# Conditioning matrices of the first stage in column halves, and the shift summed by TensorE

## What was changed

The two matrices are read in column halves (`PARTS = 2`), sc1 and sh1 slab by slab in turn, and the weights of q and k and the other two groups of row tiles are read between the halves. VectorE sums only the scale, 512 columns at a time; the shift is summed on TensorE as products of slab and conditioning column, 32 small products a half, and VectorE adds up eight columns of partial sums. With the first half of scale and shift known, inner blocks 0 to 3 of the first row group go through q and k; the order of the 16 blocks is `x_order`, and q and k of both row groups collect in four PSUM banks (`FIRST`). ScalarE writes both the rounded and the full shifted rows, VectorE does one subtraction. The ga product follows after all q and k. The building of the masks on VectorE (`masks()`) goes from the start to a place behind the last of the 16 blocks. The inner index is now split as (k p) in place of (p k) for x and w_in.

```diff
-                return [("q", 0), ("k", 0), ("ga", 0), ("q", 1), ("k", 1), ("ga", 1), ("a", 0), ("a", 1)]
+                return [("ga", 0), ("ga", 1), ("a", 0), ("a", 1)]
...
-    X_BANK = [2, 3, 4, 5, 6, 1, 2, 3, 4, 5, 6, 7, 2, 3, 4, 5]
-    X_AHEAD = 6
+    PARTS = 2
+    KP = KD // PARTS
+    x_order = [(g, k) for part in range(PARTS) for g in range(2) for k in range(KP * part, KP * part + KP)]
+    X_BANK = [4, 5, 6, 7] + [(4, 5, 6)[i % 3] for i in range(12)]
+    early_order = [(v, part, k) for part in range(PARTS) for k in range(KD) for v in range(2)]
+    AST_SLOTS = 16
...
             load_x(1)
-            load_early("sc1")
-            load_early("sh1")
+            load_early(0)
             load_chunk(0)
+            load_chunk(1)
             for g in range(2, NT // 2):
                 load_x(g)
-            for n in range(1, WSLOTS):
+            load_early(1)
+            for n in range(2, WSLOTS):
                 load_chunk(n)
...
+            def x_evac(i):
+                g, k = x_order[i]
+                act.wait_ge(xb_ready, i + 1)
+                gs, dst = GS1[:, k:k + 1], slice(g * HALF, (g + 1) * HALF)
+                A(HT[:, k, dst], XB[i], ACT.Identity, scale=gs, bias=SH1[:, k:k + 1])
+                A(HFULL[:, k, dst], XB[i], ACT.Identity, scale=gs, bias=SH1[:, k:k + 1]).then_inc(xh_ready, 1)
...
-            masks()
...
-                    V.scalar_tensor_tensor(out=HFULL[:, k, hs], in0=XB[i], scalar=GS1[:, k:k + 1],
-                                           in1=HT[:, k, hs].bitcast(F32), op0=ALU.mult,
-                                           op1=ALU.subtract).then_inc(xt_done, 1)
-                    v_.wait_ge(xt_done, i + 1)
-                    V.tensor_scalar(HL[:, k, hs], HFULL[:, k, hs], SH1[:, k:k + 1], None, ALU.add).then_inc(xl_ready, 1)
+                V.tensor_tensor(HL[:, k, hs], HFULL[:, k, hs], HT[:, k, hs].bitcast(F32), ALU.subtract).then_inc(xl_ready, 1)
...
-            early_slices(0, ACC, range(2, KD))
-            early_slices(1, ACCB, range(KD))
...
+            scale_slices(0, range(3, KD))
+            bias_columns()
+            columns(0)
+            lows(0, k_chunks(0))
+            for i in range(4):
+                x_low(i)
+            scale_slices(1, range(4))
             scale_rows(1)
+            scale_slices(1, range(4, KD))
+            columns(1)
+            for i in range(4, 16):
+                x_low(i)
             v_.wait_ge(wg_high, 1)
             V.tensor_tensor(WGS[:, :, RANK:2 * RANK], WGA[:], WGS[:, :, 0:RANK].bitcast(F32), ALU.subtract).then_inc(wg_low, 1)
-            x_low(1)
+            masks()
             v_.wait_ge(later_in, 16 * 7)
...
+            def shift_slices(part):
                 for k in range(KD):
+                    n = early_order.index((1, part, k))
+                    pe.wait_ge(slab_in[n % AST_SLOTS], 16 * (n // AST_SLOTS + 1))
+                    for b in range(KP):
+                        last = MM(SUM_SH[part][:, b, k:k + 1], AST[:, n % AST_SLOTS, b * P:(b + 1) * P], CA[:, k:k + 1],
+                                  start=True, stop=True)
+                    last.then_inc(sh_used, 1)
...
+            shift_slices(0)
+            for i in range(4):
+                x_transposes(i)
+            scale_sums(0)
+            for i in range(4):
+                first_block(i)
+            pe.wait_ge(xh_ready, 4)
+            shift_slices(1)
+            for i in range(4, 7):
+                x_transposes(i)
+            scale_sums(1)
+            for i in range(4, 8):
+                first_block(i)
+                x_transposes(i + 3)
+            for i in range(8, 13):
+                first_block(i)
+                x_transposes(i + 3)
+            for i in range(13, 16):
+                first_block(i)
```

More of the change, by code:

```diff
@@ L161, in layer_kernel @@
                  ("lg", 6), ("wo", 7, 1, 4, 8), ("x1T", 7), ("lg", 7), ("rank", 1), ("tab", 1)]
-    X_BANK = [2, 3, 4, 5, 6, 1, 2, 3, 4, 5, 6, 7, 2, 3, 4, 5]
-    X_AHEAD = 6
+    PARTS = 2
[4 more added lines that the diff above has]
+    AST_SLOTS = 16
+    first_products = [("q", 0), ("k", 0), ("q", 1), ("k", 1)]
     jobs += [(0,) + j for j in k_jobs(0)]
@@ L217, in layer_kernel @@
         C8 = at("C8", 206.625, [P, KD])
[L218 to L222, removed]
+        IOI = at("IOI", 199, [P, P], I32)
+        IOJ = at("IOJ", 199.5, [P, P], I32)
+        XOR = at("XOR", 202.25, [P, P], I32)
+        MT1 = at("MT1", 202.75, [P, P])
+        MT2 = at("MT2", 203.25, [P, P])
         WH = at("WH", 64, [P, WSLOTS, KD, P], F32R)
@@ L231, in layer_kernel @@
         GVH = at("GVH", 120, [P, NT, 2 * P])
-        AST = at("AST", 96, [P, 8, D])
+        AST = at("AST", 96, [P, AST_SLOTS, HALF])
+        BROW = at("BROW", 200, [3 * KD, P])
         XN = at("XN", 172, [P, 2, D])
@@ L385, in layer_kernel @@
         XB = [PS[:, b * HALF:(b + 1) * HALF] for b in X_BANK]
-        COL = [PS[:, b * HALF:b * HALF + KD] for b in (7, 0)]
+        BIAS = PS[:, 2 * HALF:2 * HALF + 3 * KD]
+        SUM_SC = [PS[:, b * HALF:b * HALF + KP] for b in (0, 7)]
+        SUM_SH = [PS[:, b * HALF + 64:b * HALF + 64 + KP * KD].rearrange("p (b k) -> p b k", b=KP) for b in (1, 7)]
+        FIRST = {(name, half): PS[:, b * HALF:(b + 1) * HALF] for b, (name, half) in enumerate(first_products)}
         SQ = PS[:, 2 * HALF:4 * HALF]
@@ L414, in layer_kernel @@
         x_in = [sem(f"x_in{i}") for i in range(NT // 2)]
-        c_in = sem("c_in")
         small_in = sem("small_in")
@@ L426, in layer_kernel @@
         br_in = sem("br_in")
-        slab_in = [sem(f"slab_in{i}") for i in range(8)]
+        slab_in = [sem(f"slab_in{i}") for i in range(AST_SLOTS)]
         ar_in = [sem(f"ar_in{i}") for i in range(2)]
         ar_used = sem("ar_used")
-        ast_used = sem("ast_used")
+        sc_used = sem("sc_used")
+        sh_used = sem("sh_used")
         w_raw = [sem(f"w_raw{i}") for i in range(WSLOTS)]
@@ L448, in layer_kernel @@
         rr_ready = sem("rr_ready")
-        rr_h = sem("rr_h")
         xr_ready = sem("xr_ready")
@@ L453, in layer_kernel @@
         xb_ready = sem("xb_ready")
-        xt_done = sem("xt_done")
+        first_ready = sem("first_ready")
+        first_free = sem("first_free")
         ca_ready = sem("ca_ready")
@@ L520, in layer_kernel @@
         ysum_ready = sem("ysum_ready")
-        yg_in = [sem(f"yg_in{t}") for t in range(NT)]
         x2_ready = sem("x2_ready")
@@ L530, in layer_kernel, with ada_slice @@
         out_rows = out.rearrange("a (t p) d -> p (a t) d", p=P)
-        win = w_in.rearrange("a (p k) n -> p (a k) n", k=KD)
+        win = w_in.rearrange("a (k p) n -> p (a k) n", p=P)
         wo_rows = w_out.rearrange("a (v p) n -> p (a v) n", p=P)
         ada_w = [w_ada.rearrange("a (p k) n -> p (a k) n", k=KD), w_ada_final.rearrange("(p k) n -> p k n", k=KD)]
-        def ada_slice(v, k):
+        def ada_slice(v, k, lo=0, width=D):
             src, col = ADA[v]
-            return ada_w[src][:, k, col:col + D]
+            return ada_w[src][:, k, col + lo:col + lo + width]
         def col_view(vec):
@@ L548, in load_x, with load_early @@
                 sp.dma_start(XR[:, 2 * g:2 * g + 2, :], x_rows[:, 2 * g:2 * g + 2, :]).then_inc(x_in[g], 16)
[L550 to L555, removed]
+            def load_early(part):
+                for n, (v, p, k) in enumerate(early_order):
+                    if p == part:
+                        if n >= AST_SLOTS:
+                            sp.wait_ge((sc_used, sh_used)[v], (n - AST_SLOTS) // 2 + 1)
+                        sp.dma_start(AST[:, n % AST_SLOTS, :], ada_slice(EARLY[v], k, part * HALF, HALF)).then_inc(
+                            slab_in[n % AST_SLOTS], 16)
             def load_chunk(n):
@@ L573, in _ @@
                     if (u, name) in chunk_at:
-                        last_use[chunk_at[(u, name)]] = number[(u, name, 1)]
+                        last_use[chunk_at[(u, name)]] = number[(u, name, 1) if u else (0, "ga", 0)]
                 for job in gv_jobs(u) + gate_jobs(u):
@@ L645, in _ @@
             for t in range(NT):
-                sp.dma_start(YG[t][:, :, :], ys_rows[:, 0:3:2, t, :]).then_inc(yg_in[t], 16)
+                sp.dma_start(YG[t][:, :, :], ys_rows[:, 0:3:2, t, :]).then_inc(slab_in[8 + t], 16)
             for t in range(NT):
@@ L665, in _ @@
             pool.dma_start(tab_d.rearrange("(p n) a -> p (n a)", p=C), ZT[:]).then_inc(table_zero, 16)
-            pool.wait_ge(ast_used, KD + 4)
+            pool.wait_ge(sc_used, 6)
             with nc.allow_non_contiguous_dma(reason="short vectors"):
@@ L678, in _ @@
                 pool.dma_start(GCOL[:, 2, :], norm_f_g.rearrange("(p k) -> p k", k=KD)).then_inc(later_in, 16)
+            pool.wait_ge(sc_used, PARTS * KD - 2)
             n = 0
@@ L798, in _ @@
             A = nc.scalar.activation
-            act.dma_start(C8[:], col_view(c)).then_inc(c_in, 16)
-            act.wait_ge(c_in, 16)
```

(144 more changed lines are left out.)

## What the kernel has to compute

```python
c_act = jax.nn.silu(c)
mod = c_act @ w_ada[l] + b_ada[l]                 # w_ada: 1024 x 6144
sh1, sc1, gt1, sh2, sc2, gt2 = jnp.split(mod, 6, axis=-1)
h = modulate(rmsnorm(x, norm1_g[l]), sh1, sc1, dt)  # rmsnorm(x) * g * (1 + sc1) + sh1
proj = h @ w_in                                   # q, k, v, gates, ga, ... of all heads
...
log_alpha = log_sigmoid(ga @ gla_w_a2 + gla_b_a) / 16   # first head pairs; then chunked scan
x = x + gt1 * mix
...                                               # second norm, 32 experts, final norm
```

## Where the time went without the edit

| what | value |
| --- | --- |
| median of 3 runs | 1076.1 us (1073.42 to 1076.52) |
| the profiled execution: time, span | 1072.46 us, 1070.6 us |
| mean granted TensorE clock | 0.974 |
| busy: TensorE, VectorE, ScalarE | 92%, 75%, 49% of the span |
| busy in the first 40 us: TensorE, VectorE | 16.98 us, 31.02 us |
| DMA in 10 to 20 us | 397 GB/s |

### Profiler output for the unedited kernel

The page is one execution under the profiler, slowest core; times in us unless marked ns, Lnnn a source line. Parts: engine busy times, 40 slices in busy tenths (PEclk is TensorE's granted clock), DMA queues, the critical chain, the costliest instruction groups (busy, mean ns, idle before and its releaser), DMA issues.

```text
span 1070.6 us, 15630 instructions
## 1 busy us (share of the span) xinstructions
PE 987.1 (92%) x5654; PEld 774.7 (72%) x5654; DVE 797.7 (75%) x1482; ACT 527.1 (49%) x921; POOL 180.9 (17%) x275
## 2 busy tenths in 40 slices
PE   2898998999998999999989999789999999999996
PEld 2568778978897998979977787356666666666642
DVE  7768669935993877959676674868888878878828
ACT  4454432654275545655561322266666565665532
POOL 0200100000100000000010000235465334333200
PEclk9799989999999999999989999899999999999998
DMA  9732523231313233130490212799999999999275
GB/s 362 233 111 86 151 97 108 80 99 51 112 57 119 79 100 99 60 99 1 132 401 5 79 40 103 285 355 343 364 370 372 355 362 369 350 367 351 103 303 210
DMA packets 79882, 206.78 MB, mean 193 GB/s; under 512 B 11751, under 2 KB 40503, under 8 KB 71629
## 3 DMA queue, kind: packets, MB, share of 16 engines
q1 hardware_dynamic: 58080, 156.25, 40.2%
q0 software_dynamic: 15120, 43.72, 12.3%
q10 hardware_dynamic: 6620, 6.00, 1.8%
HBM read 189.61 MB, written 24.71 MB: 200 GB/s over the span
## 4 chain that ended last, share of the span: by engine, by line
PE 56%; DVE 22%; DMA 12%; issue 4%; ACT 4%; SPq 0%; ACTq 0%; DVEq 0%; POOL 0%; POOLq 0%
PE PS L1956 11%; PE PS L1958 10%; PE PS L1957 10%; DMA WGU<-in_w_exp_up 9%; PE PS L2227 3%; DVE AT L1426 3%; PE PS L2021 3%; DVE ACC L1252 3%; PE PS L2235 2%; PE PS L2234 2%; PE PS L2233 2%; DVE WL L1317 1%; PE PS L2195 1%; PE PS L2337 1%; PE PS L2041 1%
## 5 line engine op out<-in xcount | busy, mean ns | idle before, releaser
L1956 PE MATMUL PS<-WH,HT 128*128 128x256 f32 x512 | 147.8, 289 | 5.1 <-ACT GVB L917 3.1
L1957 PE MATMUL PS<-WL,HT 128*128 128x256 f32 x512 | 145.7, 285 | 0.0
L1958 PE MATMUL PS<-WH,HL 128*128 128x256 f32 x512 | 145.7, 285 | 0.0
L1793 DVE TENSOR_TENSOR WGL<-WGU,WGH 128x1024 fp32r<-128x1024 f32 x96 | 116.9, 1219 | 22.2 <-ACT WGH L1160 21.2
L1160 ACT ACTIVATE WGH<-WGU 128x1024 fp32r<-128x1024 f32 x96 | 98.5, 1060 | 49.0 <-DMA WGU<-in_w_exp_up 38.7
L1426 DVE COPY_PREDICATED AT<-MASK,PS 128x64 f32<-128x64 uint8 x320 | 72.7, 227 | 65.4 <-PE PS L2032 46.4
L1956 PEld LDWEIGHTS PS<-WH,HT 128*128 128x128 f32 x512 | 99.2, 194 | 7.9 <-issue 7.9
L1957 PEld LDWEIGHTS PS<-WL,HT 128*128 128x128 f32 x512 | 99.1, 194 | 0.0
L1958 PEld LDWEIGHTS PS<-WH,HL 128*128 128x128 f32 x512 | 99.1, 193 | 0.0
L2233 PE MATMUL PS<-WGH,XGTH 128*96 128x512 f32 x192 | 88.5, 461 | 0.0
L1831 DVE TENSOR_TENSOR WDL<-WDN,WDH 128x2048 fp32r<-128x2048 f32 x32 | 73.3, 2291 | 16.8 <-ACT WDH L1170 16.7
(11 more groups left out here) (355 smaller groups left out, 2312.9 us busy)
## 6 DMA issues: line engine op xcount, KB each, us to landing
WGU<-in_w_exp_gate SPq DMA_DIRECT2D x32, 1024.0 KB, 13.0
WGU<-in_w_exp_up SPq DMA_DIRECT2D x32, 1024.0 KB, 21.4
WDN<-in_w_exp_down SPq DMA_DIRECT2D x32, 1024.0 KB, 15.8
AR<-in_w_ada POOLq DMA_DIRECT2D x32, 512.0 KB, 3.9
WF<-in_w_in SPq DMA_DIRECT2D x28, 512.0 KB, 5.3
AST<-in_w_ada SPq DMA_DIRECT2D x16, 512.0 KB, 8.9
AR<-in_w_ada_final POOLq DMA_DIRECT2D x16, 512.0 KB, 4.5
YG<-expert_rows SPq DMA_DIRECT2D x8, 1024.0 KB, 12.5
```

Of the source, the lines that this page charges most:

```text
L1793: V.tensor_tensor(WGL[s][:, :, ks, :], WGU[s][:, :, ks, :], WGH[(NCH * s + c) % 4][:].bitcast(F32), ALU.subtract).then_inc(wgl_ready, 1)
L1956: MM(ps, wh, xh, start=first, stop=False)
L1957: MM(ps, wh, xl, start=False, stop=False)
L1958: return MM(ps, wl, xh, start=False, stop=last)
```

## Expected

VectorE's program order was taken to bound the first 100 us: last low part at 64 us, plus 7.1 and 24.2, starts the decays at 95.3 us, 6 us late. 1076.1 + 6 gives 1082; predicted 1081.5 us, range 1072 to 1088.

## Measured

New time over old: 1.0204, so slower.

The changed kernel takes 1098.07 us, median of 4 runs (1097.16 to 1101.4), against 1076.31 us for the kernel before in the same runs (1073.42 to 1078.85): a ratio of 1.0204, 95% interval 1.0177 to 1.0230, some 22 us slower. The forecast had the direction; the time lies 10 us above its range.

The account below looks back on a forecast made before the run.

Parts of the forecast that it names:

- the second half lands near 37 us: Matrix loads: rows, q and k weights and both matrix halves, 13.6 MB, put the second half's arrival near 37 us.
- the fifth block starts near 44 us: VectorE: four scaled row tiles and the last scale slabs precede the second half's columns, so block five starts near 44 us.
- 13.6 MB at 397 GB/s behind a slow start: Loads of rows, q and k weights and both matrices: size and rate used to time the second half, near 37 us.
- VectorE's order, from the last low part to the decays: VectorE, first 100 us: constants, two weight splits and eight gt1 slabs take 24.2 us; the late masks add 7.1 us.
- A block with its transposes: Each inner block: six passes of 0.23 us and four transposes of 0.15 us, 2.0 us; nine end at 62 us.
- the later stages gave nothing back: Kernel behind the decays: the 6 us delay was to stay whole, 1076.1 + 6 = 1082 us.
- the break-even for the last low part: Rows on VectorE: with the masks behind it, the last low part must end by 57.5 us; about 64 us was expected.
- the early start on four blocks: First four inner blocks: starting them early was to be eaten by the wait for the second half.
- the strongest counter-case: Last low part ends at 54 us, decays begin at 85 us, time 1072 us; chance of over 0.3% faster 0.17.

## Afterwards

### Why the prediction was right in direction and wrong in size

The forecast was 1081.5 us, range 1072 to 1088; measured were 1098.07. Two moments of the trace carry the argument: the end of the last low part of the rows (`HL`, what VectorE has to finish before the last of the 16 inner blocks can go through q and k), and the start of the decays on VectorE (`FD`), which come behind it in VectorE's program.

**The main cause of the loss is the sum of the shift on TensorE.** The change took eight slab sums of the shift off VectorE and made 64 products of it, which take 13.74 us for the first half of the columns and 9.68 us for the second. They stand in TensorE's program ahead of the transposes that everything behind needs, so their length is on the path: the chain of waits of the changed kernel goes through all of them. With three quarters of them left out (the shift is then not computed), and all loads, waits and writes kept, the last low part of the rows ended at 69.32 us in place of 82.86, and the kernel took 1087.82 us in place of 1098.07. With the shift summed on VectorE again, half by half, it ended at 72.86 us and the kernel took 1091.54 us. The lower clock has a share in the products' length: at the 0.103 us a record that the chip took at the upper clock, the 128 records (two a product) would come to 13.2 us in place of 23.4, an estimate; no run kept the clock up.

**The step that failed.** The prediction went from "the second half lands near 37 us" straight to "the fifth block starts near 44 us", by VectorE's order. TensorE's 32 products a half had no term in that sum at all: it was taken for granted that they keep up with the slabs. They do not. Putting the transpose of the bias rows behind them let them start 5.2 us earlier, and the 32 of the first half still took 13.79 us. The rows to size them by were in the trace of before: the chain of waits there has the partition sums of the old kernel, eight such products of 128 weights and one column, two records each (start, length, engine, tile, line):

```profile
32.41 3.98 PE PS L1921 x16
```

By that row 32 products take about 16 us, an estimate. The fifth block began at 61.46 us, 17.5 us later than forecast. With three quarters of the products left out it began at 48.81 us: 12.65 us of the miss are the missing term. The other 4.8 us are a second error, the landing of the slabs: near 42.6 us in that run, not 37. The forecast had 13.6 MB at 397 GB/s behind a slow start; the run moved 290 and 326 GB/s from 20 to 30 us, and 339 GB/s on average up to 42.6 us. Why the rate fell was not tried.

**What held.** That VectorE's order, from the last low part to the decays, sets the time: 24.2 us before, and 31.32 us after, which is 24.2 plus the 7.1 us of the masks. The kernel before with only the masks moved took 1083.45 us, 7.4 us more. A block with its transposes was put at 2.0 us; in the changed kernel's chain, at the upper clock, the spacing is 1.8 us. And the later stages gave nothing back: from the start of the decays to the end of the span it is 981.5 us in the kernel before, 985.3 us in the changed one and 983.2 to 987.0 us in the six others. One slip in the sums changed nothing: the break-even for the last low part, put at 57.5 us, is 64.9 less 7.1, or 57.8.

**The account.** At the start of the decays the change stands 25.06 us behind: 13.5 us for the shift's products above a quarter of them (82.86 less 69.32), 7.1 us for the masks, and 4.4 us for the rest (69.32 less 64.91). With a quarter of the products and the masks back at the start, both together, the median is 1082.20 us. The chain of that run puts the remaining 6 us down to the second half's slabs, which land only near 42.7 us; in the kernel before the last slab sum had ended at 32.4 us. Weights and rows stand in front of those slabs in the queue (the second half's loads are issued from 20.9 us on in the changed kernel, where the kernel before has issued all sixteen slabs by 22.7 us), and the early start on four blocks doesn't make up for it. That the order of the loads is the cause of this part was argued from the chain and not tried. Nor was its rival, the order of the programs. By `x_order` the fifth to eighth blocks take the second row group through the first half of the columns, and need nothing of the second half; but TensorE's program has the second half's products ahead of their transposes, and VectorE's the second half's columns ahead of their low parts. In that run the row tiles of the second group were scaled by 40.6 us, the last of the products began at 42.73 us, and the fifth block at 49.27 us.

**Why the strongest counter-case did not come.** It had the second half landing early and the slabs of the next conditioning matrix (gt1), which VectorE sums just ahead of the decays, coming faster without weight loads beside them. The half landed late, near 42.6 us even where most products were left out. The three waits for gt1 slabs came to 12.7 us in the changed kernel against 12.9 us before; and with the masks put back at the start the slabs were loaded together with two loads of weights, and the first wait for them was 7.07 us in place of 4.40.

**What stays open.** The two profiled executions differ by 28.9 us, the medians by 22. Runs of one kernel lie 4 to 8 us apart, and the profiled ones here are at opposite ends of theirs; part of the 25.06 us at the decays, and most of the 3.8 us that are added behind them, may be such scatter.

### What to carry to other kernels

When work moves to an engine that is less busy in that stretch, price it in that engine's own rows and look where it lands in its program: what stands ahead of the first instruction that everyone waits for is on the path, even on an engine that was idle. Work that was free because it ran during a load is not free at another place of the same engine. And when a load is split in halves so as to start early, ask whether what is read between the halves pushes the second half back by more than the first half brings; and whether work that needs the first half only stands behind the second in a program, as four blocks did here. No run here tried another order of either.

### What the runs showed of the hardware that was not expected

**A one-column product took as long as its weight load.** In the changed kernel, counted by windows on the shift's line alone (stretch, busy us and instructions of TensorE and of its weight loads, clock, DMA share, GB/s):

```profile
20.00:28.00 8.00, 8.00 (x40) 8.00 (x39) 0.50 1.11 292
46.00:49.00 3.00, 3.00 (x29) 3.00 (x28) 1.00 0.00 0
49.00:51.00 2.00, 2.00 (x15) 2.00 (x14) 0.71 0.00 0
51.00:55.00 4.00, 4.00 (x21) 4.00 (x20) 0.50 0.75 266
```

A record takes 0.20 us at 0.50 (1.2 GHz) and 0.103 us at 1.00 (2.4 GHz), and a float32 product has two. With four columns in place of one, a record of the thinned-out sum cost about the same, 0.12 us (0.95 us for eight, at a granted clock of 0.97 from 35 to 40 us), and so did a transpose, with 128 columns and one record: 0.11 us (0.44 us for four at 69.26 us in the changed kernel's chain, at a clock of 1.00). One, four and 128 columns cost nearly the same; common to the three is a load of 128 weight columns. A smaller load was not tried. The Trainium skill, in "TensorE: Matmul & The Clock Gate", section "LDWEIGHTS (loading the stationary operand)", says that the load's time goes by the number of weight columns, and gives a formula that makes 107 ns for 128, an estimate by that page. The trace agrees at the upper clock; at the lower one it shows twice that, and the measurement decides.

**The clock fell while TensorE was busy.** In the same rows the granted clock is 1.00 from 46 to 49 us and 0.50 from 51 to 55 us, and TensorE shows no idle time between, with 2.00 of 2.00 us busy from 49 to 51 us. What it did in that stretch were one-column products and their weight loads alone.

**The product behind the wait ran at a lower clock.** From 114 to 126 us TensorE of the changed kernel was busy 4.76 of 12 us, waiting for the values' evacuation behind the decays; in the kernel before, in the 12 us before the same product, it was busy 9.19 of 12 us. The windows over this wait and over the fourth value product, the changed kernel first, then the kernel before (stretch, busy us and instructions of TensorE, weight loads, VectorE, ScalarE and GpSimd, then clock, DMA share, GB/s):

```profile
114.00:126.00 12.00, 4.76 (x40) 4.55 (x38) 11.62 (x20) 2.34 (x3) 0.53 (x1) 0.81 0.16 54
126.00:133.00 7.00, 6.60 (x35) 6.63 (x36) 7.00 (x12) 3.61 (x5) 0.00 (x0) 0.59 0.00 0
```

```profile
89.00:101.00 12.00, 9.19 (x77) 8.98 (x75) 11.62 (x20) 3.90 (x5) 0.53 (x1) 1.00 0.17 55
101.00:108.00 7.00, 6.67 (x50) 5.90 (x50) 7.00 (x13) 4.13 (x6) 0.00 (x0) 1.00 0.00 0
```

Over the product the clock is 0.59 in place of 1.00. From its start to the row product behind it this product took 8.34 us (126.40 to 134.74) against 5.98 us (101.33 to 107.31): 2.4 us more for the same work, on top of the 25 us of delay.
